# A two-layer streaming encoder on eight cores: first rows turned on TensorE, one-copy eviction, deeper rings, held output items

## The diff under test

The rows of layer 0 are turned by TensorE transposes into two PS banks, and ScalarE copies them to A; all 17 items of head 0 stand ahead of the first score (LEAD0 = 17). A block leaves PO in one copy into OC, and TensorE waits for that copy alone. The rings of stored keys and values and of turned queries and keys have five buffers (three before), the ring of later normalised rows three (two before), and ScalarE's squares write to a buffer of their own. Six output items (HELD = 48 matmuls) stay behind in both layers until the steps are over. Three eighths of the output weights of layer 0 are loaded earlier, the second pair of MLP weights later; a norm follows one step later; in layer 1 the projections of a step come before the scores of the step after next.

```diff
-LEAD0 = 8
+LEAD0 = 17
+HELD = 48
...
-            m = min(can, m + step)
+            m = min(can, m + step, 240 - HELD)
...
-        m = min(can, m + 7)
+        m = min(can, m + 7, 240 - HELD)
...
-        XL = [at("xl%d" % i, B_AT + 8704 + 4096 * i, [128, D], F32) for i in range(3)]
-        XA = [at("xa%d" % i, B_AT + 21760 + 2048 * i, [128, D], BF16) for i in range(4)]
-        growa = at("growa", B_AT + 21760 + 8192, [128, D], F32)
-
-
-        OC = [at("oc%d" % i, 57344 + 1056 * i, [128, 2, 130], F32) for i in range(2)]
+        ident = at("ident", B_AT + 8704, [128, 128], BF16)
+        XA = [at("xa%d" % i, B_AT + 8960 + 2048 * i, [128, D], BF16) for i in range(4)]
+        JKA = [at("jka%d" % i, B_AT + 17152 + 2048 * i, [128, D], BF16) for i in range(2)]
+        growa = at("growa", B_AT + 21248, [128, D], F32)
+        XL = [at("xl%d" % i, R2_AT + 4096 * i, [128, D], F32) for i in range(4)]
+
+
+        KV = [at("kv%d" % i, (65536 + 1024 * i) if i < 4 else 53248, [128, 2, 128], F32) for i in range(5)]
+        QK16 = [at("qk16_%d" % i, 54272 + 512 * i, [128, 2, 128], BF16) for i in range(5)]
+        OC = at("oc", 57344, [128, 2, 258], F32)
...
-        XN = [at("xn%d" % i, R2_AT + 2048 * i, [128, D], BF16) for i in range(2)]
-        grow = at("grow", R2_AT + 4096, [128, D], F32)
-        RL = [at("rl%d" % i, R2_AT + 8256 + 2048 * i, [128, 512], F32) for i in range(2)]
+        XN = [at("xn%d" % i, R2_AT + 2048 * i, [128, D], BF16) for i in range(3)]
+        grow = at("grow", R2_AT + 6144, [128, D], F32)
+        RL = [at("rl%d" % i, R2_AT + 10240 + 2048 * i, [128, 512], F32) for i in range(2)]
+        JK = at("jk", R1_AT + 16384, [128, D], BF16)
...
+        def turn_bank(t):
+
+            return PS[t % 2][:, 0, :].bitcast(BF16)
...
-            def turn_first_rows(t):
-                e.wait_ge(xn_done.sem, xn_done.at(t + 1))
-                e.dma_start_transpose(out=A[:, :, t * 128:(t + 1) * 128], in_=XA[t % 4][:]).then_inc(*xa_in[t % 4].up())
...
             def turn_queries_keys(q):
                 u, t = q // NT, q % NT
                 e.wait_ge(rot_done.sem, rot_done.at(q + 1))
                 if u >= 2:
                     e.wait_ge(score_done.sem, score_done.at(L0["head_at"][u - 1]))
-                e.dma_start_transpose(out=QKT[u % 2][:, :, t * 128:(t + 1) * 128], in_=QK16[q % 3][:].rearrange("p a d -> p (a d)")).then_inc(*qk_in[q % 3].up())
+                e.dma_start_transpose(out=QKT[u % 2][:, :, t * 128:(t + 1) * 128], in_=QK16[q % 5][:].rearrange("p a d -> p (a d)")).then_inc(*qk_in[q % 5].up())
             def store_keys_values(q):
                 u, t = q // NT, q % NT
                 e.wait_ge(vst_done.sem, vst_done.at(q + 1))
-                e.dma_start(out=akv_d[t * 128:(t + 1) * 128, :, u * 128:(u + 1) * 128], in_=KV[q % 3][:]).then_inc(*kv_out[q % 3].up())
+                e.dma_start(out=akv_d[t * 128:(t + 1) * 128, :, u * 128:(u + 1) * 128], in_=KV[q % 5][:]).then_inc(*kv_out[q % 5].up())
...
+
+                        e.wait_ge(xn_done.sem, xn_done.at(NT))
+                        load_cache(0)
+                    if q == 119:
+
+                        e.wait_ge(item_done.sem, item_done.at(119))
+                        e.dma_start(out=Wo[0][:, 0:3, :], in_=wao_d[:, 0:3, :]).then_inc(*wo_in[0].up())
+                    if q == 135:
+
+                        e.wait_ge(rot_done.sem, rot_done.at(136))
+                        e.wait_ge(item_done.sem, item_done.at(136))
+                        e.dma_start(out=Wo[0][:, 3:8, :], in_=wao_d[:, 3:8, :]).then_inc(*wo_in[0].up())
+
+                        e.wait_ge(pv_done.sem, pv_done.at(L0["head_at"][7]))
+                        e.wait_ge(prod_done.sem, prod_done.at(136))
+                        e.dma_start(out=W1[0][0][:], in_=wff1_d[0, 0]).then_inc(*w1_in[0].up())
...
             def mlp(l):
-                load_w1(l, 1)
-                load_w2(l, 1)
                 squares(l, 0)
                 for i, (fg, bi) in enumerate(work):
-                    if bi == 1 and 1 <= fg < 3:
+                    if bi == 1 and fg < 3:
                         load_w1(l, fg + 1)
-                    if bi == 2 and 1 <= fg < 3:
+                    if bi == 2 and fg < 3:
                         load_w2(l, fg + 1)
...
-                if q >= 3:
-                    e.wait_ge(v_done.sem, v_done.at(q - 2))
-                    e.wait_ge(kv_out[q % 3].sem, kv_out[q % 3].at(q // 3))
-                e.tensor_copy(KV[q % 3][:, 1, :], PF[:, q % 2, 256:384]).then_inc(*vst_done.up())
+                if q >= 5:
+                    e.wait_ge(v_done.sem, v_done.at(q - 4))
+                    e.wait_ge(kv_out[q % 5].sem, kv_out[q % 5].at(q // 5))
+                e.tensor_copy(KV[q % 5][:, 1, :], PF[:, q % 2, 256:384]).then_inc(*vst_done.up())
             def block_sums(n):
                 b = L0["blocks"][n]
                 m = 2 if b["j"] < 8 else 1
-                oc, of, s8 = OC[n % 2], OF[n % 2], S8[n % 3]
+                of, s8 = OF[n % 2], S8[n % 3]
                 e.wait_ge(pv_done.sem, pv_done.at(b["at"] + 1))
-                e.reciprocal(s8[:, 0:m], PO[:, 0:m, 129]).then_inc(*end_step.up())
-                e.tensor_copy(oc[:, 0:m, :], PO[:, 0:m, 0:130])
+                if n:
+                    e.wait_ge(sums_out.sem, sums_out.at(n))
+                e.tensor_copy(OC[:, 0:m, :], PO[:, 0:m, 0:258]).then_inc(*po_out.up())
+                e.wait_ge(po_out.sem, po_out.at(n + 1))
+                e.reciprocal(s8[:, 0:m], OC[:, 0:m, 129]).then_inc(*end_step.up())
+                e.tensor_scalar(of[:, 0:m, 128], OC[:, 0:m, 128], RT_EPS, 1.0, ALU.mult, ALU.mult)
                 e.wait_ge(end_step.sem, end_step.at(3 * n + 1))
-                e.scalar_tensor_tensor(s8[:, 0:m], PO[:, 0:m, 128], neglam[:, 0:1], s8[:, 0:m], ALU.mult, ALU.mult).then_inc(*end_step.up())
-                e.tensor_scalar(of[:, 0:m, 128], PO[:, 0:m, 128], RT_EPS, 1.0, ALU.mult, ALU.mult)
+                e.scalar_tensor_tensor(s8[:, 0:m], OC[:, 0:m, 128], neglam[:, 0:1], s8[:, 0:m], ALU.mult, ALU.mult).then_inc(*end_step.up())
                 e.wait_ge(end_step.sem, end_step.at(3 * n + 2))
                 for i in range(m):
-                    ins = e.scalar_tensor_tensor(of[:, i, 0:128], PO[:, i, 130:258], s8[:, i:i + 1], oc[:, i, 0:128], ALU.mult, ALU.add)
+                    ins = e.scalar_tensor_tensor(of[:, i, 0:128], OC[:, i, 130:258], s8[:, i:i + 1], OC[:, i, 0:128], ALU.mult, ALU.add)
                 ins.then_inc(*sums_out.up())
...
+            first_rows(0)
+            first_rows(1)
             for g in range(-LEAD0, L0["end"]):
                 for n in L0["done"][g - 1]:
                     block_sums(n)
-                for n in L0["done"][g - 2]:
-                    block_scale(n)
                 for q in L0["out_items"][g]:
-                    if q + 3 < NT:
-                        first_rows(q + 3)
+                    if q + 2 < NT:
+                        first_rows(q + 2)
                     if q < 136:
                         products(q)
                     else:
                         add_rows(0, q, q - 136)
+                    if q == 12:
+                        lambda_sums()
+                    if q == 15:
+                        lambda_value()
                 for n in L0["done"][g - 1]:
                     block_squares(n)
-                for k in L0["norms"][g]:
+                for n in L0["done"][g - 2]:
+                    block_scale(n)
+                for k in L0["norms"][g - 1]:
                     later_rows(k)
...
+            def first_rows_out(t):
+                e.wait_ge(turn_done.sem, turn_done.at(t + 1))
+                e.activation(out=A[:, :, t * 128:(t + 1) * 128], in_=turn_bank(t).rearrange("p (k c) -> p k c", k=8), func=AF.Copy).then_inc(*a_done.up())
...
+            for t in range(NT):
+                if 8 + 2 * t < NT:
+                    load_x(8 + 2 * t)
+                if 9 + 2 * t < NT:
+                    load_x(9 + 2 * t)
+                if t + 2 < NT:
+                    first_squares(t + 2)
+                first_rows_out(t)
...
+            def later_squares(place, t):
+                e.wait_ge(sq_done.sem, sq_done.at(place))
+                squares(place, h[:, t, :], JK[:])
...
                 if st["first"] and st["n"]:
-                    e.wait_ge(sums_out.sem, sums_out.at(st["n"]))
+                    e.wait_ge(po_out.sem, po_out.at(st["n"]))
...
+            def turn_first_rows(t):
+                if t == 0:
+                    e.wait_ge(ident_in.sem, ident_in.at(1))
+                if t >= 2:
+                    e.wait_ge(a_done.sem, a_done.at(t - 1))
+                e.wait_ge(xn_done.sem, xn_done.at(t + 1))
+                for kc in range(8):
+                    ins = e.transpose(turn_bank(t)[:, kc * 128:(kc + 1) * 128], XA[t % 4][:, kc * 128:(kc + 1) * 128], ident[:])
+                ins.then_inc(*turn_done.up())
+
```

(6 more changed lines are left out.)

## What the kernel has to compute

```python
# layer 0 (differential attention), layer 1 (band attention on shared K/V)
hn = rmsnorm(h, g_attn[0])
q, k, v = jnp.split(hn @ w_a_qkv[0], 3, axis=-1)      # 8 heads, q and k as two halves of 64
q, k = rope(q), rope(k)                                # k and v are outputs too
s = einsum(q, k) * HEAD_DIM ** -0.5                    # block-causal mask, or the cache + new rows
p = softmax(s)
o = (p[:, :, 0] - lam * p[:, :, 1]) @ v
o = rmsnorm(o, a_subln) * (1.0 - lam0)
h = h + o @ w_a_o
h = h + square(relu(rmsnorm(h, g_mlp[0]) @ w_ff1[0])) @ w_ff2[0]
k_sh, v_sh = split(rmsnorm(h, g_kv) @ w_kv, 2)         # shared keys and values, outputs too
q = rmsnorm(h, g_attn[1]) @ w_b_q
s = einsum(q, k_sh) * HEAD_DIM ** -0.5 + bias          # own chunk and 8 before it
h = h + (softmax(s) @ v_sh) @ w_b_o
h = h + square(relu(rmsnorm(h, g_mlp[1]) @ w_ff1[1])) @ w_ff2[1]
y = rmsnorm(h, g_final)
```

## Baseline

| | |
|---|---|
| median of 3 runs | 2236.05 us (2232.94 to 2510.51) |
| profiled execution | 2240.69 us, span of its slowest core 2239.1 us |
| spans of the cores | 2221.0 to 2239.1 us |
| TensorE busy | 1889.3 us (84%) |
| VectorE, ScalarE, GpSimd busy | 790.8, 757.1, 650.3 us |
| chain that ended last | PE 67%, DMA 14% (stores of keys and values 6%) |
| mean granted TensorE clock | 0.945 |

### Its profile

How to read it: one execution, slowest core, us unless ns; L and a number is a source line. 1 busy time by engine, 2 the same in 40 slices (tenths; PEclk the granted TensorE clock), 3 DMA queues, 4 the chain that set the end, 5 groups by cost and what they waited for, 6 DMA issues and landing times.

```text
span 2239.1 us, 42656 instructions; the slowest of 8 cores (2221.0 to 2239.1 us)
## 1 busy us (share of the span) xinstructions
PE 1889.3 (84%) x14752; PEld 994.0 (44%) x14752; DVE 790.8 (35%) x1912; ACT 757.1 (34%) x1068; POOL 650.3 (29%) x1252
## 2 busy tenths in 40 slices
PE   0587789887858699999999988788756999999997
PEld 0254455444434344444444445455422444444443
DVE  1555454554434412121122434455434311111134
ACT  1354455444424321212122324555522212111132
POOL 1444444443421142423334101110001323323242
PEclk9799999999979899999999999999968999999999
DMA  9645454454552450111105452535354600303012
GB/s 238 122 90 105 92 111 92 91 103 93 92 113 47 102 90 1 38 38 38 38 8 97 71 95 60 98 66 91 73 95 92 118 1 1 76 1 76 1 66 94
DMA packets 232288, 168.58 MB, mean 75 GB/s; under 512 B 173296, under 2 KB 215312, under 8 KB 227600
## 3 DMA queue, kind: packets, MB, share of 16 engines
q0 software_dynamic: 11664, 75.86, 19.0%
q1 hardware_dynamic: 217968, 81.09, 17.2%
q10 hardware_dynamic: 2448, 8.91, 1.3%
HBM read 169.54 MB, written 32.01 MB: 90 GB/s over the span
## 4 chain that ended last, share of the span: by engine, by line
PE 67%; DMA 14%; DVE 6%; issue 6%; ACT 3%; POOL 2%; SPq 1%; DVEq 0%; POOLq 0%; ACTq 0%
PE ps L1336 20%; PE po L1318 10%; PE pf L1318 10%; DMA akv<-kv 6%; PE pf L1192 5%; PE po L1266 4%; DMA A<-xn 3%; PE pf L1385 3%; PE ps L1229 2%; PE pf L1381 2%; DMA A<-xa 2%; PE ps L1429 2%; DMA B<-on 2%; ACT pt L1161 2%; PE pf L1200 2%
## 5 line engine op out<-in xcount | busy, mean ns | idle before, releaser
L957 DVE TENSOR_TENSOR h<-ps,h 128x1024 f32<-128x1024 f32 x136 | 166.5, 1224 | 734.2 <-PE ps L1336 734.2
L1093 ACT ACTIVATE pt<-ps 128x1024 bf16<-128x1024 f32 (+2 forms) x312 | 299.7, 962 | 320.6 <-PE ps L1229 222.9
L1192 PE MATMUL pf<-wqkv,A 128*128 128x384 bf16 x1088 | 241.7, 346 | 85.5 <-DMA A<-xa 59.2
L1266 PE MATMUL po<-vx,pt 128*128 128x129 bf16 x2176 | 183.4, 230 | 81.0 <-DVE of L880 80.8
L1112 ACT ACTIVATE rl<-po 128x512 f32<-128x512 f32 (+1 forms) x160 | 84.5, 532 | 486.5 <-PE po L1318 479.9
L722 POOL TENSOR_TENSOR h1a<-rl 128x512 bf16<-128x512 f32 (+1 forms) x160 | 145.5, 912 | 254.3 <-ACT rl L1112 252.6
L722 POOL TENSOR_TENSOR h1b<-rl 128x512 bf16<-128x512 f32 (+1 forms) x160 | 144.9, 912 | 255.1 <-ACT rl L1112 254.7
L1266 PEld LDWEIGHTS po<-vx,pt 128*128 128x128 bf16 x2176 | 154.5, 103 | 139.9 <-issue 110.1
L1161 ACT ACTIVATE pt<-ps 128x768 bf16<-128x768 f32 (+2 forms) x184 | 153.3, 866 | 103.1 <-DVE ps L990 38.7
L1192 PEld LDWEIGHTS pf<-wqkv,A 128*128 128x128 bf16 x1088 | 86.1, 100 | 178.9 <-issue 142.9
L624 POOL TENSOR_TENSOR kv<-tc,ts 128x128 f32<-128x128 f32 x136 | 61.7, 454 | 341.2 <-DVE ts L860 269.6
(11 more groups left out here) (135 smaller groups left out, 2464.1 us busy)
## 6 DMA issues: line engine op xcount, KB each, us to landing
akv<-kv SPq DMA_DIRECT2D x136, 128.0 KB, 2.6
y<-ys SPq DMA_DIRECT2D x17, 512.0 KB, 2.6
cv<-cavx POOLq DMA_DIRECT2D x8, 1040.0 KB, 15.4
ck<-cakt POOLq DMA_DIRECT2D x8, 1024.0 KB, 10.3
w1a<-w_ff POOLq DMA_DIRECT2D x4, 2048.0 KB, 20.3
w2a<-w_ff POOLq DMA_DIRECT2D x4, 2048.0 KB, 13.9
w1b<-w_ff POOLq DMA_DIRECT2D x4, 2048.0 KB, 15.6
w2b<-w_ff POOLq DMA_DIRECT2D x4, 2048.0 KB, 20.1
```

Of the source, the lines that this page charges most:

```text
L957: e.tensor_tensor(h[:, t, :], PS[k % 2][:].rearrange("p a n -> p (a n)"), h[:, t, :], ALU.add).then_inc(*hadd_done[l].up())
L1093: e.activation(out=PT[g % 3][:, :, 0:n], in_=PS[g % 2][:, :, 0:n], func=AF.Exp, scale=0.125).then_inc(*exp_done.up())
L1192: ins = e.matmul(PF[:, q % 2, 0:384], A[:, kc, t * 128:(t + 1) * 128], W[u % 2][:, kc, :], start=(kc == 0), stop=(kc == 7))
L1266: ins = e.matmul(PO[:, i, a * 129:a * 129 + 129], pt[:, a, c:c + 128], vx[:, 2 * st["i"] + b, 1 - a:130 - a], start=(st["first"] and b == ...
```

## Expected

TensorE was taken to set the end nearly everywhere, with its idle time in the attention stages and seams to win. Terms 33 + 60 + 20 + 18 + 5 = 136 us, some of it lost, gave 2110 us, range 2070 to 2165.

## On the chip

Run time went down by 5.3%.

The changed kernel takes 2120.63 us (2105.78 to 2134.27, 4 runs) against 2239.42 us for the kernel before on the same occasions. The ratio is 0.947, with a 95% interval of 0.942 to 0.953: 119 us, 5.3%. The profiled execution has a span of 2132.0 us on its slowest core (2081.6 to 2132.0 on the eight).

The account below looks back on a forecast made before the run.

Parts of the forecast that it names:

- What bounds the kernel: Nearly everywhere TensorE, busy 84% of the span; winnable is its idle time in the two attention stages and their seams.
- Layer 0's attention, forecast 60 us: Layer 0 attention: five buffers and one PSUM copy win about 60 of 91 us of waits for sums and value copy.
- 12 us for the output weights: Seams: of the 15.2 us wait for output weights, 12 us won by loading three eighths ahead and holding items.
- The opening, forecast 33 us: Opening: rows turned by TensorE, not DMA, bring the old kernel's state at 110 us near 75 us, about 33 us less.
- The failed step: Opening: projections follow the loads of x, ending near 55 us; all 17 items of head 0 precede the first score.
- The starting point: Opening: at 110 us the old kernel has all 17 items of head 0 and about 12 us of score and value work.
- The forecast's own rival, a serial chain of 8 us a tile: Opening: one chain for 17 tiles, scores start near 150 us, later gains shrink to 40 us: 2270 us; slower, chance 0.02.
- Layer 1's order of work, forecast 5 us: Layer 1: projections placed ahead of scores give a few us more, 5.
- Layer 1's tail, forecast 18 us by a third row buffer: Layer 1: a third row buffer shrinks 21.9 us of waits for row additions; the 22.6 us turned-block wait mostly stays: 18 us.
- Seam of layer 0, forecast 8 us: End of layer 0's attention stage: 8 us won, beside the 12 us for output weights.
- the 136 us of the sum: Whole kernel: opening 33, layer 0 attention 60, seams 20, layer 1 row waits 18, projections ahead of scores 5.
- 10 us off for the clock and for transfers that collide: Whole kernel: some of the 136 us sum is lost to the granted clock or colliding transfers, giving 2110 us.

## Afterwards

### Why the prediction was right, and which of its terms were off

The change made the kernel faster by 119 us, 2239 to 2121 us (ratio 0.947, 0.942 to 0.953); the forecast was 2110 us, 126 us less than before, in a range of 2070 to 2165. The main cause is idle time of TensorE that went away in the two attention stages: in layer 0 for the largest part because VectorE and GpSimd no longer stop for slow stores at a ring of three, in layer 1 because of the order of TensorE's own work. With the rings of keys and values and of queries and keys alone put back to three buffers the kernel took 2162.1 us, and layer 0's last exponential came 39 us later; VectorE's wait for stores rose from 1.1 to 52.4 us, GpSimd's from 1.9 to 70.9 us. With layer 1's order alone put back the kernel took 2157.8 us, and seven of its heads took 268.9 us and not 243.3.

The forecast was a sum of terms by stage. To compare them the stages are cut at certain exponentials and relus, by medians over the cores. One cut needs a correction. At head 1's first exponential the changed kernel is only 16 us ahead (161.9 to 145.5 us), but it has more projections behind it. TensorE's groups up to that point, core 4, before and after:

```profile
L1192 PE MATMUL pf<-wqkv,A 128*128 128x384 bf16 x203 | 48.5, 374 | 73.2 <-DMA A<-xa 59.2 <-DVE kv L865 14.0
```

```profile
L1219 PE MATMUL pf<-wqkv,A 128*128 128x384 bf16 x265 | 58.6, 356 | 0.7 <-ACT A L1093 0.4 <-DVE kv L878 0.3
...
L1317 PE MATMUL ps<-ident,xa 128*128 128x128 bf16 x136 | 12.8, 252 | 40.5 <-DMA ident<-c_ident 21.8 <-DVE xa L838 18.7
```

The 62 more are about 14 us of TensorE's time in heads 1 to 6 (where 864 of them took 188.5 us before), and by head 7 both kernels have done the same. So at equal work the opening won about 30 us (an estimate: 16 + 14), and the rest of layer 0's attention, 66 us by the marks, about 52.

- **What bounds the kernel.** The forecast said that TensorE's idle time in the attention stages and seams is all there is to win. Right in the main: the MLP stretches changed by 4 us at most (457.7 to 453.9 us, 479.5 to 481.0 us), and TensorE's busy share rose from 84% to 88%. A smaller part came from the clock, as shown below.
- **Layer 0's attention, forecast 60 us, and 12 us for the output weights.** About 52 us at equal work, 20 less than forecast (from head 1's first exponential to layer 0's last, 579.5 to 513.8 us, less the 14). The cause was right and two sizes were too large. On core 4 the waits for the sums and for the value copy, 91 us before, fell by 45 us and not by 60. And the wait for layer 0's output weights fell from 15.2 to 10.5 us there (13.5 us on the slowest core), where 12 us had been counted as won: loading three eighths of them earlier did not take the wait away. By single parts put back, counted up to that last exponential, the rings are worth 39 us (12 of them in the opening), the one-copy eviction 18 us (the kernel without it took about 2139 us), and the scaling behind the products 14 us (without it 2136 us). The last was not forecast at all. With all three back, and no held items, the kernel took about 2188 us and lost 61 us up to that point, against 71 for the single parts, so they overlap only a little. Some 15 us of the stretch of head 7 stay won in that kernel; on core 4 TensorE's wait for the exponential in layer 0 fell from 12.1 to 3.2 us. The load of the MLP weights and the spread of the items are left as causes, and were not tried alone.
- **The opening, forecast 33 us.** The size was near, about 30 us at equal work, but not by the path foretold. The failed step is that projections would follow the loads of x. On core 4 the last tile of x lands at 46 us, and the 17th item is projected only at 79 us. TensorE first waits 21.8 us for the identity; from then on the items follow at GpSimd's pace of 3.3 us each (read from the trace, as no run made its part shorter), with one stop of 2.4 us for a store, and the first exponential comes not earlier but 5 us later (78.5 to 83.6 us), though with 17 items behind it and not 8. The eighth item is projected at 49 us where it was 77. With the stores of head 0 cut to one row the first exponential came only 2.7 us earlier. The transposes themselves (12.8 us) do fall into idle time, as forecast: TensorE still idles 40.5 us ahead of them. The starting point was misread too: at 110 us the old kernel had projected 12 of the 17 items and not all of them (98 of their 136 matmuls, from 45.5 to 109.5 us on core 4). The deep rings matter here as well: with rings of three back, head 1 came 12 us later at the same work. The forecast's own rival, a serial chain of 8 us a tile, did not come: the limit is one engine's work, 3.3 us a tile.
- **Layer 1's order of work, forecast 5 us.** Far too small: 27 us (270.5 to 243.3 us for seven heads), 25.6 us of which went with the order alone. The waits of TensorE for the exponential (49.9 us in 50 waits) stood in the profile before and were not priced. Placed ahead of the scores, the projections run while ScalarE still works, and the waits fall to 18.9 us.
- **Layer 1's tail, forecast 18 us by a third row buffer.** This mechanism failed. The waits for row additions, 21.9 us before on core 4, are 31.5 us there now, and 39.6 us on the slowest core. The wait for a turned block (22.6 us), which the forecast let stand, went away, and one for layer 1's output weights came (12.4 us on core 4). The stretch from head 7's first exponential to the first relu fell from 129.6 to 116.6 us in the one profile of the changed kernel, but was 125.0 to 129.6 us in the kernels with parts put back, whose layer 1 tail is the same except for the held items or the order. From the last exponential to the first relu the single cores took 62 to 63 us before and 50 to 75 us after, the slowest core longest, with a longest wait for row additions of 6.9 us on the shortest and 33.8 us on the longest. Core 4 of the changed kernel, chain from 1540 to 1625 us:

```profile
1552.14 30.83 DMA A<-xn
...
1583.04 0.69 DVE h L928
...
1583.87 6.98 PE pf L1433 x25
```

  One turn of rows lands after 30.83 us, VectorE stands behind it at the next norm (29.7 us in three waits), and with it the addition that frees TensorE's bank; the third buffer did not cover such a landing.
- **Seam of layer 0, forecast 8 us.** 5 us (35.6 to 30.8 us), 4 of them by the held items. In layer 1 holding six items gave nothing measurable.
- **Not forecast.** Some 10 us between the first relu of layer 0 and the first exponential of layer 1 (573.4 to 563.8 us); no run separates them.

On the median core the gain is 135 us (2230.0 to 2094.8 us), and that this meets the 136 us of the sum is luck. Layer 0's attention (20 us too much), the opening and the seam (3 us each) and layer 1's tail (5 us or more) were balanced by layer 1's order (22 us too little) and the 10 us between the layers. That the slowest core, which the metric takes, gained less (119 us by the medians of the runs) is the spread of the cores, in heads 1 to 6 of layer 0 (395 to 416 us by core, 452 to 460 before) and in layer 1's tail; the forecast had no term for it, only 10 us off for the clock and for transfers that collide.

The clock gave a small part of the gain. The rows of core 4 for heads 1 to 6, before and after, show the granted clock last but two:

```profile
162.00:617.00 455.00, 372.77 (x4349) 228.65 (x4350) 226.25 (x946) 222.44 (x231) 194.43 (x507) 0.93 0.50 97
```

```profile
145.00:550.00 405.00, 360.75 (x4331) 225.35 (x4332) 250.62 (x941) 227.65 (x237) 188.24 (x484) 0.96 0.56 108
```

The mean granted clock is 0.96 and not 0.93, a mix of more time at 2.4 GHz and less at 1.2 GHz. TensorE had idled less. The 12 us less of busy time are mostly fewer projections in this stretch (852 and 813 matmuls). What the clock gave is seen on groups that are equal in number, projections and products with the values in all of layer 0 on core 4, before and after:

```profile
L1192 PE MATMUL pf<-wqkv,A 128*128 128x384 bf16 x1088 | 241.7, 346 | 85.5 <-DMA A<-xa 59.2
L1266 PE MATMUL po<-vx,pt 128*128 128x129 bf16 x2176 | 183.4, 230 | 81.0 <-DVE of L880 80.8
```

```profile
L1219 PE MATMUL pf<-wqkv,A 128*128 128x384 bf16 x1088 | 238.0, 340 | 0.7 <-ACT A L1093 0.4 <-DVE kv L878 0.3
L1293 PE MATMUL po<-vx,pt 128*128 128x129 bf16 x2176 | 179.3, 226 | 49.9 <-DVE oc L888 49.0 <-ACT pt L1122 0.2
```

That is 8 us less for the same work. The Trainium skill (TensorE: Matmul & The Clock Gate, the part on the HAM clock gate) says that the array is throttled by default and that activity lifts it; these rows agree.

### What to carry to other kernels

A wait that names a vector operation may be a DMA two steps back: look at what that engine itself waited for before you price a shorter chain of operations, and size every ring that shares its queue with the slow landings (here 14 to 31 us beside the loads of x, weights and cache, where a store's median over the whole kernel is 2.6 us), or the next ring of three takes the stop over. On an in-order engine, put work that may wait for others behind the work that frees a bank, and put independent matmuls ahead of the instruction that waits: the two reorderings cost nothing and were worth 14 and 26 us. A faster first step brings the result no earlier while a slower engine sets the pace behind it (here GpSimd, 3.3 us an item). And before you compare two kernels at a mark, count what each has done by then: 62 matmuls of difference hid half of what the opening won.

### What the runs showed of the hardware

Cutting a store from 128 KB to 1 KB did not make it land sooner among other transfers: 13.9 us for a whole one and 13.1 us for a short one, one store each, both issued during the loads of x and behind turns of queries and keys on the same queue. Those turns took a median of 11.2 us (issued between 28 and 48 us) with whole stores and 12.7 us with the short ones, so the stores' bytes were not what they waited for. Between 150 and 175 us, where a head's weights and cache are loaded, the answer on the DMA of core 4 of the changed kernel is:

```profile
q0 software_dynamic: 576, 2.90, 69.9%
q1 hardware_dynamic: 3571, 1.15, 24.1%
...
akv<-kv SPq DMA_DIRECT2D x5, 128.0 KB, 8.0
qkt<-qk SPq DMA_TRANSPOSE x5, 4.4
B<-on SPq DMA_TRANSPOSE x4, 11.1
```

The software queue, which carries the loads of weights and cache, takes 69.9% of the engines' time, and a store's median landing is 8.0 us, 2.6 us in the whole kernel. The Trainium skill (DMA: Bandwidth & Descriptors, the section on queues, rings and completion order) says that each DMA engine serves the queue rows that have work in turn, a packet at a time. That fits a small transfer that is slow among large ones; no run here separates it from what lay ahead in the same queue.
